# A head's outputs as one group, and its key-value sums in three groups, in the gated linear attention of a diffusion step

## The chip, the cores and the metric

The kernel runs on one core of one Trainium2 chip. The metric is device microseconds of one execution. The engines that matter are TensorE (PE, with its weight loads shown apart as PEld), VectorE (DVE), ScalarE (ACT), GpSimd (POOL) and SyncE (SP), which work side by side and wait for one another through semaphores.

## The reference, cut to what matters

One step of a two-layer model on 640 tokens (512 latent, 128 context), 1024 wide. Layer 0 mixes tokens with gated linear attention of four heads, layer 1 with differential softmax attention; a SwiGLU network follows each. Only the four heads of layer 0 are touched here. For one head, with chunks of 64 tokens (ten in all), forward and backward:

```
b = cumsum(log_a)                       # log_a from a gate, per chunk
q_d = q * exp(b);  k_d = k * exp(-b);  k_end = k * exp(b_last - b)
A  = mask(q_d @ k_d.T);  o_intra = A @ v
dS = k_end.T @ v                        # one per chunk and direction
S_in, S_final = scan(S -> exp(b_last) * S + dS)
o  = o_intra + q_d @ S_in               # both directions are added, then normed
```

The mixer projects h with one large matrix into q, k, v and r, and the output o is normed, multiplied by silu(r) and projected again.

## The kernel before

**Units and periods.** TensorE works through layer 0 in periods p = 0 to 3, one for each head. A period has six projection units (`gla_unit`, 0 to 5: q, k, two halves of v, two halves of r). A unit is eight slices, k = 0 to 7, and each slice is six matmuls of 320 columns in `tile_products` (L669: high and low parts of weights and activations, two token halves). All six units accumulate in `acc[0]`, so a unit begins when ScalarE has read the one before. Small pieces of work of the heads stand between slices, in an order written out by hand in `gla_period` of each engine. Work that finishes head p-1 stands in period p.

**The small pieces.** `gates` (L823) makes two gate products Z0 and Z1; `scores` (L842) the masked-to-be products A0 and A1; `five` (L832) five transposes; `kv_sums` (L869) the dS of some chunks, with a contraction of 64 rows; `gla_ada` (L704) one block of a conditioning map, with 32 output columns for each weight. `outputs` makes o: for each tile t of 128 tokens one attention product (L884, all 128 rows and columns) and the state products (L887), which write 64 output partitions each: four for a latent tile, two for the context tile t = 4. Tiles 0 to 3 are the group Oa and tile 4 is the group Ob. In the trace an fp32 matmul of these pieces is two MATMUL records, so that a latent tile shows 2 records of L884 and 8 of L887.

**Three buffers in a ring.** All results of small pieces go through three PSUM buffers (called work, side and acc in the profile), taken in turn in the order of `GLA_RING`. The piece at place i takes the buffer of the piece at place i-3, and `gla_begin` waits until that one has been read out. The places that matter: Z0 is 1, Z1 is 2, Oa is 3 and Ob is 4, so Oa takes the buffer of AD2 and Ob that of Z0. Z0 and Z1 are read by ScalarE (`gate_read`, L1388). ScalarE's order at the start of a period is: the read of unit 0 (`q_read`, L1426, which needs the whole unit), then Z1, then Z0.

**Order around the change in period p on TensorE.** AD2 of head p-1; slices 0 to 5 of unit 0; `gates(p)`; slices 6 and 7 of unit 0; Oa of head p-1; unit 1; Ob of head p-1; unit 2; and further on, after unit 4: OT0 (transposes of o, which `o_gate` on VectorE reads, L2184), KE0, DB0 (dS of four chunks), AD1, DB1, two slices of unit 5, DF0, two slices, A0, DF1, the rest of unit 5, OT1, DX. After the last period, head 3's AD2, Oa and Ob follow one another. VectorE adds the dS into the states (`states`, L2135), and copies o out (`o_copy`, L2149).

Of the kernel before, what the change touches and what calls it, by code (L numbers as in the profile page):

```python
# [20 lines left out]
P = 128  # L21
# [4 lines left out]
NT = T // P  # L26
# [5 lines left out]
GH, DK, DV = 4, 128, 256  # L32
RANK, TAU = 16, 16.0
CH = 64
# [36 lines left out]
def program(nc, x_prompt, x_sample, state_f, state_b, cache_k, cache_v, c, c_ctx, w_ada, b_ada, g_mix, g_ffn,  # L71
# [3 lines left out]
    with ctx:  # L75
# [257 lines left out]
        def state_out(d, n):  # L333
            if n >= SCH:
# [8 lines left out]
        bufs = [b.rearrange("p b n -> p (b n)") for b in buf2]  # L343
        NB = len(bufs)
        GLA_RING = [("AD2", -1), ("Z0", 0), ("Z1", 0), ("Oa", -1), ("Ob", -1), ("AD0", 0), ("VT0", 0), ("KE1", 0),
                    ("A1", 0), ("VT1", 0), ("OT0", -1), ("KE0", 0), ("DB0", 0), ("AD1", 0), ("DB1", 0), ("DF0", 0),
                    ("A0", 0), ("DF1", 0), ("OT1", -1), ("DX", 0)]
        GLA_END = {name: b for name, b in (("AD3", 0), ("OT0", 0), ("OT1", 1), ("AT", 1))}
        gla_turns = [(name, p + off) for p in range(GH + 1) for name, off in GLA_RING if 0 <= p + off < GH]
        gla_turns = [(name, h) for name, h in gla_turns if h < GH - 1 or name not in GLA_END]  # L350
# [11 lines left out]
        def gla_done(h, name):  # L362

            b, _, n = gla_place[name, h]
            return gla_mm[b], n + 1
# [297 lines left out]
        def _(pe):  # L663
# [143 lines left out]
            def gla_begin(h, name):  # L807

                b, n, _ = gla_place[name, h]
                if n:  # L810
                    pe.wait_ge(gla_free[b], n)
                elif b == 0:
                    pe.wait_ge(xn_ready, KD)
                return bufs[b]
# [43 lines left out]
            def kv_sums(h, name):  # L858
                if not gla_live(h):
                    return  # L860
                for d in range(2):
                    if any(d == part for part, _ in KV[name]):
                        pe.wait_ge(*gla_freed(h, f"KE{d}"))
                for j in range(2):
                    pe.wait_ge(*gla_freed(h, f"VT{j}"))
                out = gla_begin(h, name)
                for i, (d, n) in enumerate(KV[name]):
                    rows = slice(n % 2 * CH, n % 2 * CH + CH)
                    mm = pe.matmul(out[:, kv_cols(i, n)], k_end[rows, d, n // 2, :], v_tok[rows, n // 2, :],  # L869
                                   start=True, stop=True)  # L870
                mm.then_inc(gla_done(h, name)[0], 1)

            def outputs(h, part):
                if not gla_live(h):
                    return
                name = ("Oa", "Ob")[part]
                pe.wait_ge(attn_ready, h + 1)
                for d in range(2):
                    pe.wait_ge(*kv_step(h, d, NDS - 1))
                out = gla_begin(h, name)  # L880
                for t in (range(4) if part == 0 else (4,)):
                    r = slice(t % 4 * DV, t % 4 * DV + DV)
                    inter = [(d, cc) for d in range(2) for cc in range(2) if state_in(d, 2 * t + cc) is not None]
                    pe.matmul(out[:, r], attn[:, t * P:(t + 1) * P], v_tok[:, t, :], start=True, stop=False,  # L884
                              skip_group_check=True)
                    for i, (d, cc) in enumerate(inter):
                        mm = pe.matmul(out[cc * CH:(cc + 1) * CH, r],  # L887
                                       q_d[d][:, t * P + cc * CH:t * P + (cc + 1) * CH],
                                       state_in(d, 2 * t + cc), start=False, stop=(i == len(inter) - 1),
                                       skip_group_check=True)  # L890
                mm.then_inc(gla_done(h, name)[0], 1)

            def o_turn(h, j):
                if not gla_live(h):
# [4 lines left out]
            def gla_ada(h, j):  # L899
                if not gla_live(h):  # L900
                    return
                ada_sums(ada_of(h, j), gla_begin(h, f"AD{j}")).then_inc(ada_mm, 4)

            def gla_unit(h, u, a, b):
                if not gla_live(h) or (h == 0 and u == 0):
                    return
                pair, slot = 3 * h + u // 2, u % 2
                if a == 0:
                    pe.wait_ge(lo_ready, unit(pair, slot) + 1)
                    pe.wait_ge(acc_free[1 - slot], pair + slot)  # L910
                for k in range(a, b):
                    mm = tile_products(slot, k, KD, h_hi_k, h_lo_k, acc[0])
                    if k == KD - 1:
                        mm.then_inc(unit_mm, 1)
# [29 lines left out]
            def gla_period(p):  # L944
                gla_ada(p - 1, 2)
                gla_unit(p, 0, 0, 6)
                gates(p)
                gla_unit(p, 0, 6, 8)
                outputs(p - 1, 0)
                gla_unit(p, 1, 0, 8)  # L950
                outputs(p - 1, 1)
                gla_unit(p, 2, 0, 8)
                gla_ada(p, 0)
                gla_unit(p, 3, 0, 2)
                v_turn(p, 0)
                gla_unit(p, 3, 2, 6)
                k_end_turn(p, 1)
                gla_unit(p, 3, 6, 8)
                scores(p, 1)
                gla_unit(p, 4, 0, 5)  # L960
                v_turn(p, 1)
                gla_unit(p, 4, 5, 8)
                o_turn(p - 1, 0)
                k_end_turn(p, 0)
                kv_sums(p, "DB0")
                gla_ada(p, 1)
                kv_sums(p, "DB1")
                gla_unit(p, 5, 0, 2)
                kv_sums(p, "DF0")
                gla_unit(p, 5, 2, 4)  # L970
                scores(p, 0)
                kv_sums(p, "DF1")
                gla_unit(p, 5, 4, 8)
                o_turn(p - 1, 1)
                kv_sums(p, "DX")
# [16 lines left out]
                gla_period(p)  # L992
            h = GH - 1
            gla_ada(h, 2)
            outputs(h, 0)
            outputs(h, 1)
            first_out(0, 0, KD - 2)
            gla_ada(h, 3)
            first_out(1, 0, 2)
# [883 lines left out]
        def _(dve):  # L1883
# [231 lines left out]
            def states(h, name):  # L2115
                if not gla_live(h):
                    return
                dve.wait_ge(*gla_done(h, name))
                dve.wait_ge(st_in, 32 * (h + 1))
                if h:  # L2120
                    for part in ("Oa", "Ob"):
                        dve.wait_ge(*gla_done(h - 1, part))
                    for d in range(2):
                        if (d, 8) in KV[name] or (d, 9) in KV[name]:
                            dve.wait_ge(st_out[d], 16 * h)
                src = gla_buf(h, name)
                for i, (d, n) in enumerate(KV[name]):
                    step = {"0": 0, "1": 4, "X": 8}[name[-1]] + (0 if name == "DX" else i)
                    if step:
                        dve.wait_ge(*kv_step(h, d, step - 1))  # L2130
                    before = state_in(d, n)
                    if before is None:
                        op = dve.tensor_copy(state_out(d, n), src[:, kv_cols(i, n)])
                    else:
                        op = dve.scalar_tensor_tensor(out=state_out(d, n), in0=before, scalar=decay[:, d, n:n + 1],  # L2135
                                                      in1=src[:, kv_cols(i, n)], op0=ALU.mult, op1=ALU.add)
                    op.then_inc(kv_step(h, d, step)[0], 1)
# [76 lines left out]
            def gla_period(p):  # L2214
                k_ended(p, 1)
                k_decayed(p, 0)
                o_variance(p - 1)
                q_decayed(p, 1)
                unit_split(p, 4)
                v_copy(p, 0)  # L2220
                k_ended(p, 0)
                q_decayed(p, 0)
                masked(p, 1)
                o_norm(p - 1)
                unit_split(p, 5)
                v_copy(p, 1)
                o_gate(p - 1, 0)
                states(p, "DB0")
                gla_ada(p, 1)
                states(p, "DB1")  # L2230
                states(p, "DF0")
                masked(p, 0)
                states(p, "DF1")
                unit_split(p + 1, 0)
                mask_sum(p)
                o_gate(p - 1, 1)
                states(p, "DX")
                unit_split(p + 1, 1)
                gla_ada(p, 2)
                unit_split(p + 1, 2)  # L2240
                o_copy(p, 0)
                unit_split(p + 1, 3)
                o_copy(p, 1)
                log_decay(p + 1, 0)
                log_decay(p + 1, 1)
                scan(p + 1, 1)
                gla_ada(p + 1, 0)
                scan(p + 1, 0)
                k_decayed(p + 1, 1)
# [495 lines left out]
```

## Time and profile before

| what | value |
|---|---|
| time, median of 3 runs | 1724.14 us (1723.69 to 1724.33) |
| span of the profiled execution, first to last instruction | 1722.5 us |
| own time of the profiled execution | not given beside its span; the timed runs are 1.2 to 1.9 us over it |
| PE busy | 1683.0 us, 98% |
| DVE busy, ACT busy | 877.7 us (51%), 676.7 us (39%) |
| PE's share of the chain that ended last | 94% |
| mean granted clock | 0.994 |

The span is read against the times: what lies around it is the same for both kernels. The periods of the four heads lie between 62 and 317 us of the span. In the timelines below, rows that follow one another on a line are merged: "x8" is eight records, the first number is the start of the first, the second the time in which at least one of them ran. Matmuls overlap their neighbours, so the time that a piece takes is the distance from its start to the start of the next piece.

### The profile page before, as it was taken

Reading aid. Unit: us, or ns where it says so; the run is one execution under the profiler, and the core shown is the slowest. Engines: PE = TensorE matmul, PEld = TensorE weight load, DVE = VectorE, ACT = ScalarE, POOL = GpSimd, SP = SyncE. Lnnn points to the kernel's source line nnn. Section 1 sums busy time; section 2 is a strip of 40 time slices with the busy share of each in tenths; the row PEclk is TensorE's granted clock in tenths of the full one; section 3 lists DMA queues with packets and bytes.
Section 4 is the critical chain, followed back from the end, with each engine's and each line's share of the span. In section 5 each row is a group of like instructions: output and inputs, shape, how many; then the busy total and the mean of one; then the engine's idle time right before and its main releaser. Section 6 shows DMA issues by size and latency. Waiting matters only on the chain.

```text
span 1722.5 us, 28029 instructions
## 1 busy us (share of the span) xinstructions
PE 1683.0 (98%) x11500; PEld 1585.5 (92%) x11500; DVE 877.7 (51%) x1429; ACT 676.7 (39%) x1034; POOL 97.4 (6%) x147
## 2 busy tenths in 40 slices
PE   6999999999999999999999999999999999999997
PEld 4878878799999999999989999988999999999997
DVE  5447446564434233444457787786744433344333
ACT  4534534343222112222347777785522221222222
POOL 1111111100000000000000000000000000000000
PEclk9999999999999999999999999999999999999999
DMA  9544544423333232323222222213222222222321
GB/s 311 166 147 147 159 157 135 156 74 110 123 123 97 63 110 76 121 82 86 66 66 79 64 73 62 76 44 98 85 74 73 78 84 62 70 73 73 91 68 61
DMA packets 228439, 170.62 MB, mean 99 GB/s; under 512 B 8724, under 2 KB 209079, under 8 KB 228343
## 3 DMA queue, kind: packets, MB, share of 16 engines
q1 hardware_dynamic: 214262, 120.36, 24.0%
q0 software_dynamic: 14080, 48.90, 8.4%
q8 instruction: 70, 1.15, 0.3%
q14 instruction: 27, 0.21, 0.0%
HBM read 160.32 MB, written 4.72 MB: 96 GB/s over the span
## 4 chain that ended last, share of the span: by engine, by line
PE 94%; DVE 3%; ACT 1%; issue 1%; DMA 1%; SPq 0%; POOL 0%; DVEq 0%; ACTq 0%; POOLq 0%
PE acc L669 79%; PE side L1156 2%; PE side L1201 1%; PE acc L1201 1%; PE side L704 1%; PE work L1130 1%; PE work L704 1%; PE side L887 1%; DVE x L2262 0%; PE acc L869 0%; PE acc L704 0%; PE acc L921 0%; PE side L869 0%; DVE h_lo L2277 0%; PE acc L1156 0%
## 5 line engine op out<-in xcount | busy, mean ns | idle before, releaser
L669 PE MATMUL acc<-h_hi,w_hi 128*128 128x320 f32 x2414 | 567.6, 316 | 6.8 <-DVE w_lo L1887 1.6
L669 PE MATMUL acc<-h_lo,w_hi 128*128 128x320 f32 x2414 | 553.1, 310 | 0.0
L669 PE MATMUL acc<-h_hi,w_lo 128*128 128x320 f32 x2414 | 553.0, 310 | 0.0
L669 PEld LDWEIGHTS acc<-h_hi,w_hi 128*128 128x128 f32 x2414 | 402.9, 189 | 38.3 <-issue 24.8
L669 PEld LDWEIGHTS acc<-h_hi,w_lo 128*128 128x128 f32 x2414 | 408.1, 189 | 0.0
L669 PEld LDWEIGHTS acc<-h_lo,w_hi 128*128 128x128 f32 x2414 | 406.9, 189 | 0.0
L1291 ACT ACTIVATE w_hi<-w_raw 128x1024 fp32r<-128x1024 f32 (+4 forms) x186 | 204.5, 1099 | 363.4 <-PE acc L669 354.1
L1887 DVE TENSOR_TENSOR w_lo<-w_raw,w_hi 128x1024 fp32r<-128x1024 f32 (+4 forms) x186 | 238.1, 1280 | 199.2 <-ACT w_hi L1291 197.0
L2322 DVE COPY shift_w<-acc 128x2 f32<-128x2 f32 x88 | 14.0, 159 | 299.9 <-PE acc L669 299.8
L669 PE MATMUL acc<-hid_hi,w_hi 128*128 128x320 f32 x704 | 160.9, 310 | 0.0
L669 PE MATMUL acc<-hid_hi,w_lo 128*128 128x320 f32 x704 | 160.5, 309 | 0.0
L669 PE MATMUL acc<-hid_lo,w_hi 128*128 128x320 f32 x704 | 160.2, 309 | 0.0
L1588 ACT ACTIVATE hid_hi<-hid_f 128x640 fp32r<-128x640 f32 (+1 forms) x44 | 32.6, 740 | 303.4 <-DVE hid_f L2341 303.4
L669 PEld LDWEIGHTS acc<-hid_lo,w_hi 128*128 128x128 f32 x704 | 117.9, 188 | 0.0
L669 PEld LDWEIGHTS acc<-hid_hi,w_hi 128*128 128x128 f32 x704 | 117.7, 188 | 0.0
L669 PEld LDWEIGHTS acc<-hid_hi,w_lo 128*128 128x128 f32 x704 | 117.6, 188 | 0.0
L2262 DVE SCALAR_TENSOR_TENSOR x<-acc,mods,x 128x320 f32<-128x320 f32 x153 | 57.6, 432 | 100.3 <-PE acc L669 100.2
L576 POOL DMA_DIRECT2D a_raw<-in_w_ada_dram x80 | 57.8, 725 | 549.0 <-PE side L704 395.0
L2348 DVE TENSOR_TENSOR hid_lo<-hid_f,hid_hi 128x640 fp32r<-128x640 f32 (+1 forms) x44 | 36.3, 825 | 42.6 <-ACT hid_hi L1588 42.6
L2341 DVE SCALAR_TENSOR_TENSOR hid_f<-up_n,shift_w,silu_g 128x512 f32<-128x512 f32 x88 | 44.7, 550 | 3.5 <-ACT silu_g L1585 0.4
L1585 ACT ACTIVATE silu_g<-gate_n,shift_w 128x512 f32<-128x512 f32 x88 | 44.0, 547 | 4.5 <-DVE gate_n L2323 4.5
L1303 ACT ACTIVATE sq<-x 128x640 f32<-128x640 f32 x28 | 20.4, 732 | 48.0 <-DVE x L2262 45.8
(393 smaller groups left out, 1680.1 us busy)
## 6 DMA issues: line engine op xcount, KB each, us to landing
a_raw<-in_w_ada_dram POOLq DMA_DIRECT2D x80, 512.0 KB, 6.1
w_raw<-in_w_ffn_gate_dram SPq DMA_DIRECT2D x44, 512.0 KB, 3.8
w_raw<-in_w_ffn_up_dram SPq DMA_DIRECT2D x44, 512.0 KB, 3.8
w_raw<-in_w_ffn_down_dram SPq DMA_DIRECT2D x32, 704.0 KB, 4.5
w_raw<-in_w_gla_in_dram SPq DMA_DIRECT2D x24, 512.0 KB, 3.9
w_raw<-in_w_diff_qkv_dram SPq DMA_DIRECT2D x24, 512.0 KB, 4.0
a_left<-in_w_ada_dram SPq DMA_DIRECT2D x8, 512.0 KB, 9.6
a_right<-in_w_ada_dram SPq DMA_DIRECT2D x8, 512.0 KB, 9.6
```

What stands on the lines that cost most here:

```text
L576: pool.dma_start(a_raw[q][:, :, :], wl[:, 2 * q:2 * q + 2, bass.ds(b % AB * 512, 512)])\
L669: mm = pe.matmul(out[:, s, 0:HALF + s * more], w[slot][:, k * P:(k + 1) * P], a(k)[:, s * HALF:(s + 1) * HALF + s * more], start=(k == 0 a ...
L704: mm = pe.matmul(out[q * CG:(q + 1) * CG, 0:512], cond_at(2 * q + j, place), a_raw[q][:, j, :], start=(b == lo and j == 0), stop=(b == hi ...
L1156: mm = pe.matmul(outs[m], qq[h % 2][rows, cols], kk[h % 2][rows, keys], start=(n == 0), stop=(n == 2))
L1201: mm = pe.matmul(out[:, 0:2 * P], vv[h % 2][:, t, :], wt[pp][:, t, :], start=(t == 0), stop=(t == SK // P - 1))
L1291: act.activation(w_hi[slot][:, 0:kt * P], w_raw[slot][:, 0:kt * P], ACT.Copy).then_inc(hi_ready, 1)
L1585: op = act.activation(silu_g[:, a:b], gate_n[:, a:b], ACT.Silu, bias=shift_w[:, 0, v:v + 1])
L1588: act.activation(hid_hi[:, bass.ds(i, 1), :].rearrange("p a n -> p (a n)"), hid_f[:, :], ACT.Copy).then_inc(hidh_ready, 1)
L1887: dve.tensor_tensor(w_lo[slot][:, 0:kt * P], w_raw[slot][:, 0:kt * P], w_hi[slot][:, 0:kt * P].bitcast(F32), ALU.subtract).then_inc(lo_rea ...
L2262: op = dve.scalar_tensor_tensor(out=xk[:, lo:hi], in0=src[:, half, lo - half * HALF:hi - half * HALF], scalar=mods[:, one, v], in1=xk[:, l ...
L2341: op = dve.scalar_tensor_tensor(out=hid_f[:, a:b], in0=up_n[:, a:b], scalar=shift_w[:, 1, v:v + 1], in1=silu_g[:, a:b], op0=ALU.add, op1=A ...
L2348: dve.tensor_tensor(dst, hid_f[:, :], up_part, ALU.subtract).then_inc(hidl_ready, 1)
```

## The change

`outputs(h)` now issues one group. It waits for the buffers of both Oa and Ob, issues the five attention products of the head one after another, then the state products of all five tiles, and signals Oa after tile 3 and Ob after tile 4. It stands where Oa stood; the place of Ob after unit 1 is empty. DB1 now follows DB0 directly and AD1 comes after both; DF1 follows DF0 directly, after four slices of unit 5, and A0 comes after both. VectorE's order and the ring follow this: DB1 is now at place 13 and takes the buffer of OT0 (place 10). The places of Z0, Z1, Oa and Ob in the ring stay.

```diff
-                    ("A1", 0), ("VT1", 0), ("OT0", -1), ("KE0", 0), ("DB0", 0), ("AD1", 0), ("DB1", 0), ("DF0", 0),
-                    ("A0", 0), ("DF1", 0), ("OT1", -1), ("DX", 0)]
+                    ("A1", 0), ("VT1", 0), ("OT0", -1), ("KE0", 0), ("DB0", 0), ("DB1", 0), ("AD1", 0), ("DF0", 0),
+                    ("DF1", 0), ("A0", 0), ("OT1", -1), ("DX", 0)]
...
-            def outputs(h, part):
+            def outputs(h):
...
-                out = gla_begin(h, name)
-                for t in (range(4) if part == 0 else (4,)):
-                    r = slice(t % 4 * DV, t % 4 * DV + DV)
+                outs = [gla_begin(h, name) for name in ("Oa", "Ob")]
+
+                def place(t):
+                    return outs[t // 4][:, t % 4 * DV:t % 4 * DV + DV]
+                for t in range(NT):
+                    pe.matmul(place(t), attn[:, t * P:(t + 1) * P], v_tok[:, t, :], start=(t % 2 == 0), stop=False,
+                              skip_group_check=True)
+                for t in range(NT):
                     inter = [(d, cc) for d in range(2) for cc in range(2) if state_in(d, 2 * t + cc) is not None]
-                    pe.matmul(out[:, r], attn[:, t * P:(t + 1) * P], v_tok[:, t, :], start=True, stop=False,
-                              skip_group_check=True)
                     for i, (d, cc) in enumerate(inter):
-                        mm = pe.matmul(out[cc * CH:(cc + 1) * CH, r],
+                        mm = pe.matmul(place(t)[cc * CH:(cc + 1) * CH, :],
...
-                mm.then_inc(gla_done(h, name)[0], 1)
+                    if t >= 3:
+                        mm.then_inc(gla_done(h, "Oa" if t == 3 else "Ob")[0], 1)
...
                 gla_unit(p, 0, 6, 8)
-                outputs(p - 1, 0)
+                outputs(p - 1)
                 gla_unit(p, 1, 0, 8)
-                outputs(p - 1, 1)
                 gla_unit(p, 2, 0, 8)
...
                 kv_sums(p, "DB0")
+                kv_sums(p, "DB1")
                 gla_ada(p, 1)
-                kv_sums(p, "DB1")
-                gla_unit(p, 5, 0, 2)
+                gla_unit(p, 5, 0, 4)
                 kv_sums(p, "DF0")
-                gla_unit(p, 5, 2, 4)
+                kv_sums(p, "DF1")
                 scores(p, 0)
-                kv_sums(p, "DF1")
                 gla_unit(p, 5, 4, 8)
...
-            outputs(h, 0)
-            outputs(h, 1)
+            outputs(h)
...
                 states(p, "DB0")
+                states(p, "DB1")
                 gla_ada(p, 1)
-                states(p, "DB1")
                 states(p, "DF0")
+                states(p, "DF1")
                 masked(p, 0)
-                states(p, "DF1")
```

## Rows read from the trace of the kernel before

**Rows 1.** The profile's page, part 1: busy time and share of each engine.
```profile
PE 1683.0 (98%) x11500; PEld 1585.5 (92%) x11500; DVE 877.7 (51%) x1429; ACT 676.7 (39%) x1034; POOL 97.4 (6%) x147
```
**Rows 2.** Stretch of period 1: length, PE busy, granted clock, DMA share, GB/s.
```profile
104.00:173.00 69.00, 69.00 (x481) 1.00 0.44 145
```
**Rows 3.** Timeline of PE: start, busy us; head 0's outputs, and head 2's first row.
```profile
111.73 0.59 PE L884 MATMUL work<-v_tok,attn 128*128 128x256 f32 x2
112.25 1.08 PE L887 MATMUL work<-state,q_d 128*64 128x256 f32 x8
113.26 0.70 PE L884 MATMUL work<-v_tok,attn 128*128 128x256 f32 x2
...
114.91 0.70 PE L884 MATMUL work<-v_tok,attn 128*128 128x256 f32 x2
...
118.19 0.56 PE L669 MATMUL acc<-h_hi,w_hi 128*128 128x320 f32 x2
118.59 0.46 PE L669 MATMUL acc<-h_lo,w_hi 128*128 128x320 f32 x2
118.88 0.46 PE L669 MATMUL acc<-h_hi,w_lo 128*128 128x320 f32 x2
...
125.34 0.59 PE L884 MATMUL side<-v_tok,attn 128*128 128x256 f32 x2
125.86 0.65 PE L887 MATMUL side<-state,q_d 128*64 128x256 f32 x4
126.47 0.54 PE L669 MATMUL acc<-h_hi,w_hi 128*128 128x320 f32 x2
126.85 0.46 PE L669 MATMUL acc<-h_lo,w_hi 128*128 128x320 f32 x2
...
248.69 0.59 PE L884 MATMUL side<-v_tok,attn 128*128 128x256 f32 x2
```
**Rows 4.** Timeline of PE: key-value sums DB1 of head 0.
```profile
88.73 1.13 PE L869 MATMUL side<-v_tok,k_end 64*128 64x256 f32 x8
89.79 0.56 PE L669 MATMUL acc<-h_hi,w_hi 128*128 128x320 f32 x2
```
**Rows 5.** Timeline of DVE: the read of the first o transpose, period 1.
```profile
153.27 0.88 DVE L2184 SCALAR_TENSOR_TENSOR o_buf<-side,vecs,r_s 128x640 f32<-128x640 f32 x1 [2.36 <-PE side L832]
```
**Rows 6.** The page's DMA issues: queue, count, KB each, us to landing.
```profile
a_raw<-in_w_ada_dram POOLq DMA_DIRECT2D x80, 512.0 KB, 6.1
```
**Rows 7.** Timeline of ACT: reads of unit 0 and Z0; head 2's Z0 last.
```profile
112.01 0.70 ACT L1426 ACTIVATE q_t<-acc 128x640 f32<-128x640 f32 x1 [9.61 <-PE acc L669]
...
113.28 0.80 ACT L1388 ACTIVATE za<-side,vecs 128x640 f32<-128x640 f32 x1
...
250.24 0.80 ACT L1388 ACTIVATE za<-acc,vecs 128x640 f32<-128x640 f32 x1
```
**Rows 8.** Timeline of ACT: the read of unit 1 in period 0.
```profile
58.27 0.70 ACT L1426 ACTIVATE k_t<-acc 128x640 f32<-128x640 f32 x1 [1.46 <-PE acc L669]
```
**Rows 9.** Timeline of PE: matmuls after a pause, with its length and releaser.
```profile
59.12 0.53 PE L669 MATMUL acc<-h_hi,w_hi 128*128 128x320 f32 x2 [0.89 <-ACT k_t L1426]
...
336.29 0.41 PE L669 MATMUL acc<-h_hi,w_hi 128*128 128x320 f32 x1 [1.59 <-DVE w_lo L1887]
...
886.49 0.47 PE L1156 MATMUL side<-kk_hi,q_hi 64*128 64x512 f32 x1 [2.65 <-DVE kk_lo L2486]
...
1164.64 0.54 PE L1156 MATMUL side<-kk_hi,q_hi 64*128 64x512 f32 x1 [2.81 <-ACT w_map L1716]
```
**Rows 10.** Stretches behind three pauses: busy time by engine, then granted clock.
```profile
335.50:338.90 3.40, 2.61 (x17) 2.61 (x18) 2.59 (x5) 1.93 (x3) 0.00 (x0) 1.00 0.30 84
...
891.90:895.30 3.40, 3.40 (x14) 3.40 (x14) 0.32 (x2) 1.76 (x7) 0.00 (x0) 0.50 0.02 5
...
1165.00:1168.40 3.40, 3.38 (x18) 2.93 (x15) 3.24 (x8) 1.82 (x3) 2.45 (x4) 0.50 0.69 187
1168.40:1171.80 3.40, 3.40 (x26) 3.39 (x26) 3.33 (x5) 1.53 (x3) 0.98 (x2) 1.00 0.91 308
```

More of the change, by code:

```diff
@@ L871, in kv_sums @@
                 mm.then_inc(gla_done(h, name)[0], 1)
-            def outputs(h, part):
+            def outputs(h):
                 if not gla_live(h):
                     return
-                name = ("Oa", "Ob")[part]
                 pe.wait_ge(attn_ready, h + 1)
```

## The prediction

> **What bounds the kernel now.** I read the page's busy shares first: TensorE is busy for 98% of the span, VectorE for half of it, ScalarE for less [rows 1]. Then the stretches by head: in period 1 TensorE is busy for all 69 us of 69, at a granted clock of 1.00, which is 2.4 GHz [rows 2]; the other periods look the same. So in this stage nothing but TensorE's own stream sets the end, and a microsecond gained or lost there moves the end by a microsecond. Third, the timeline of TensorE around the outputs, to see what a change of matmul shape costs in that stream; and last the timeline of ScalarE at the same place, because the diff makes the outputs wait for a buffer that ScalarE reads. "Faster" and "slower" mean over 0.2%, 3.4 us, about what a measurement of this kernel can tell from no change.
>
> **Outputs, the gain.** A latent tile runs in a loop from 113.26 to 114.91, 1.65 us, for two attention records and eight state records [rows 3]. How much of that is streaming? Eight state records are busy for 1.08 us and four for 0.65 [rows 3]: four more, which run as two pairs side by side, take 0.43, so 0.215 a pair. An attention record streams the same 256 columns; I take 0.215 for it too, an estimate from that row (0.52 from the first attention row to the state products is two of these and 0.09). A tile then streams for 2 x 0.215 + 4 x 0.215 = 1.29, and 0.36 is the price of going from full-width products to half-width ones and back. The first projection row behind the outputs is slowed as well: 0.40 and 0.38 to the next row where 0.29 is usual [rows 3].
> Before, a head pays 118.19 - 111.73 = 6.46 for Oa, 126.47 - 125.34 = 1.13 for Ob, and 0.11 + 0.09 in the slowed rows: 7.79 [rows 3]. After, it pays 10 attention records and 18 state pairs, 28 x 0.215 = 6.02, and one change there and back, 0.36 (its slowed row is in that): 6.38. That saves 1.41 a head; head 3, whose Oa and Ob follow one another, loses four of five changes just so. Four heads: 5.6 us.
>
> **Key-value sums, the gain.** DB1 takes 89.79 - 88.73 = 1.06 for eight records, which as four pairs stream for 0.86 [rows 3, 4]. Behind DB0 it pays the 0.86 alone: 0.20 saved. DF1 behind DF0 saves the same 0.20, and the slowed projection row behind it, 0.10, goes, while A0 keeps one change beside it. That is 0.5 a head, 2.0 us in all. AD1 and A0 only move.
> What the move makes wait: DB1 now takes OT0's buffer, whose read lasts 0.88 us and starts as the transposes end [rows 5]. KE0's five transposes and DB0's 0.86 stand between, over 1 us; I cost it at nothing, and 3 x 0.88 = 2.6 us if that cover were gone. AD1 ends 0.86 us later, and with it starts the load for AD2, which lands 6.1 us after its issue [rows 6]. Eight slices of unit 5, each three rows of 0.29 [rows 3], lie before AD2, 7.0 us, and DF0, DF1, A0, OT1 and DX besides, so this too is hidden; the load waits in GpSimd's queue for AD1 alone, and SyncE's queue for the weights is not touched. VectorE's states of DF1 come before A0's mask instead of after it, the same work in sum, and the outputs that need it come only in the next period.
>
> **Outputs, the new wait.** Before, Ob took Z0's buffer a whole unit after Z0 was made. Now the group starts where Oa started, and the wait for both buffers stands in front of its first matmul. ScalarE reads unit 0 at 112.01, then Z1, then Z0 at 113.28, which ends at 114.08 [rows 7]. It cannot start sooner, since unit 0 ends just before the group. TensorE resumed 0.15 us after the end of the read in the one plain case (58.27 + 0.70 = 58.97, then 59.12) [rows 8, 9]; so the group starts at 114.23 instead of 111.73, 2.50 us later. Behind the waiting matmul stands all of TensorE's queue; unit 1, which needs only ScalarE's read of unit 0, had been covered by Oa. For head 2 it is 250.24 + 0.80 + 0.15 - 248.69 = 2.50 again [rows 3, 7]. Heads 0, 1 and 2 pay it, 7.5 us; head 3's outputs come after the last gates and don't.
> Bounds: with no hand-over at all it is 7.05; with a first matmul slowed by 0.1 each time, 7.8. The gains, taken from rows of the same instructions, may be 0.5 off either way. Gain and pause cancel: 7.6 - 7.5 = 0.1 us faster, between 1.1 faster and 0.7 slower.
>
> **The clock, a second price of the pause.** After a pause of 1.59 us the granted clock stayed at 1.00; after one of 2.65 us it was still 0.50 (1.2 GHz) at 891.9 to 895.3, and after one of 2.81 us it was 0.50 for 3.4 us and then 1.00 again [rows 9, 10]. The new pause is at least 114.23 - 112.01 = 2.2 us long, since unit 0 had ended when its read began [rows 7], about 2.3 as the profile counts; that is nearer to the pauses after which the clock fell. A stretch of 3.4 us at 0.50 gets 14 matmuls done where 26 pass at 1.00 [rows 10]: 12/26 of 3.4 us, 1.57 us, is lost. Three falls cost 4.7 us, none costs 0; I take three, as the nearer rows say.
> The Trainium skill ("TensorE: Matmul & The Clock Gate", Seeing it yourself) warns that the recorded clock events have been found unreliable on this chip. By that the 0.50 need not be real, and the sum would stay at 0.1 us faster. Here the count of matmuls nearly halves where the record says 0.50 [rows 10], so the record stands.
> The skill's "TensorEngine Tiling (Array Packing)", Key Properties, says that a change of tiling mode drains TensorE, and the clock-gate page (Step-by-step) gives a drain about 128 cycles: 0.053 us at 2.4 GHz, an estimate. By it the two changes of a tile would cost 0.11 us, not 0.36, the gains would shrink to a third, and the kernel would be some 5 us slower still, near 1734. The row has 0.36, and it decides.
>
> **Sum.** The profiled span is 1722.5 us; the runs have 1723.69 to 1724.33, median 1724.14, so 1.6 us lie around the span and are not touched. -5.6 - 2.0 + 7.5 + 4.7 = +4.6 us: 1728.7 us.
>
> **The rivals.**
> *One or two falls of the clock* (0.28). The pause of 2.3 us lies between 1.59, which cost nothing, and 2.65, so it may bring a fall in some heads only. -0.1 + 1.6 to 3.1: 1725.6 to 1727.2 us, within the 0.2%.
> *The clock holds* (0.10). Then the gain and the pause cancel and 1724.0 us is left. For it: the pause of 1.59. Against it: the two longer ones.
> *The pause is covered* (0.10). If Z0's buffer were free at 111.73, or TensorE could do the five attention products before it waited, the gain of 7.6 us would stand: 1716.5 us, faster. It decides by the length of the pause: under (7.6 - 3.4)/3 = 1.4 us, with the clock kept, the change is over 0.2% faster. For it: only the state product of tile 4 needs Z0's buffer early on, and ScalarE idles for 9.61 us before the read of unit 0 [rows 7]. Against it: the wait stands before the first product, and ScalarE's order keeps Z0 third.
> *Long falls* (0.10). The clock stays at 0.50 for twice as long, as after 886.49 [rows 9, 10]: 3.1 us a head, 1733.3 us.
> *Three falls*, the forecast, has 0.42.
>
> **How the numbers follow.** The forecast's own range is 1727.5 to 1729.9 (the bounds of gain and pause), all but a sliver slower by over 3.4 us. Slower: 0.42 + 0.09 of the long falls + 0.03 of two falls with a small miss = 0.54. Same: 0.25 + 0.10 + 0.01 = 0.36. Faster: 0.10. The range for 8 in 10 goes from 1723.0, the lower bound of the clock that holds, to 1731.0, which leaves out most of the covered pause and of the long falls.
>
> **What would show it.** In the profile after: the five attention products as one row of ten records, some 2.2 us, the state products as one of 36, some 4 us; a pause of 2.3 us before the first in periods 1 to 3, ended by ScalarE's L1388, and none in head 3; DB1 without a change before it. Granted clock 0.50 for about 3.4 us behind each pause. It is wrong if no pause stands there, if the clock behind it is 1.00, or if a new pause shows before DB1 or AD2.

## The result: slower by half a per cent, and the profile after

The changed kernel takes 1732.37 us (median of five runs, 1731.11 to 1732.44), the kernel before 1724.14 us (1723.12 to 1725.00); the ratio is 1.0048, 95% interval 1.0037 to 1.0059. The forecast was 1728.7 us in a range up to 1731.0: slower was right, but the forecast had only 4.6 of the 8.2 us, and the time lies over its range.

The profiled run has a span of 1730.5 us, 8.0 more than before. First, who waited in the heads' stage (60 to 350 us of the span), in the view of TensorE's waits: engine and line that waited, releaser, us in total, times, longest.

```profile
PE acc L669 <- ACT k_t L1426: 3.8, 4, 1.0
PE acc L884 <- ACT za L1388: 2.3, 1, 2.3
PE side L884 <- ACT za L1388: 2.3, 1, 2.3
PE work L884 <- ACT za L1388: 2.3, 1, 2.3
PE acc L669 <- DVE w_lo L1887: 1.6, 1, 1.6
PE work L832 <- DVE a_row L2198: 0.9, 1, 0.9
```

Three lines are the forecast pauses for Z0's read. The first line is not in the forecast: four waits of a projection unit for ScalarE's read of the unit before (k_t); one of them, in period 0, was there before (59.12 in [rows 9]), three are new. The last line is new as well. The 1.6 us for `w_lo` was there before, at 336.29 [rows 9].

The timeline of TensorE after, head 0's outputs, answers to [rows 3]:

```profile
111.67 0.45 PE L669 MATMUL acc<-h_hi,w_lo 128*128 128x320 f32 x2
114.45 3.22 PE L884 MATMUL work<-v_tok,attn 128*128 128x256 f32 x8 [2.34 <-ACT za L1388]
117.46 1.06 PE L884 MATMUL side<-v_tok,attn 128*128 128x256 f32 x2
118.45 3.67 PE L889 MATMUL work<-state,q_d 128*64 128x256 f32 x32
121.96 0.60 PE L889 MATMUL side<-state,q_d 128*64 128x256 f32 x4
122.49 0.56 PE L669 MATMUL acc<-h_hi,w_hi 128*128 128x320 f32 x2
...
129.33 0.45 PE L669 MATMUL acc<-h_hi,w_lo 128*128 128x320 f32 x2
130.75 0.53 PE L669 MATMUL acc<-h_hi,w_hi 128*128 128x320 f32 x2 [0.97 <-ACT k_t L1426]
```

The pause has the 2.3 us that was forecast. Behind it ten attention records take 114.45 to 118.45, 4.0 us instead of 2.2. The state products run at their pace. At 130.75, where Ob used to stand in front of unit 2, TensorE waits for 0.97 us.

ScalarE's timeline beside it, which answers to [rows 7]:

```profile
112.24 0.70 ACT L1426 ACTIVATE q_t<-acc 128x640 f32<-128x640 f32 x1 [9.61 <-PE acc L669]
...
113.51 0.80 ACT L1388 ACTIVATE za<-side,vecs 128x640 f32<-128x640 f32 x1
...
129.90 0.70 ACT L1426 ACTIVATE k_t<-acc 128x640 f32<-128x640 f32 x1 [4.12 <-PE acc L669]
```

The stretches behind the three pauses, and one more after the first. After the bounds and the length stand the busy times of PE, PEld, DVE, ACT and POOL with their instructions, then the granted clock, the DMA share and GB/s.

```profile
115.00:118.40 3.40, 3.40 (x9) 2.27 (x7) 1.23 (x1) 3.37 (x4) 0.00 (x0) 0.50 0.00 0
118.40:121.80 3.40, 3.40 (x33) 2.27 (x34) 0.00 (x0) 0.16 (x1) 0.00 (x0) 1.00 0.53 154
186.70:190.10 3.40, 3.40 (x10) 2.65 (x8) 1.23 (x1) 3.37 (x5) 0.00 (x0) 0.50 0.00 0
258.40:261.80 3.40, 3.40 (x8) 2.75 (x9) 1.23 (x1) 3.37 (x5) 0.00 (x0) 0.50 0.00 0
```

The clock fell to 0.50 (1.2 GHz) behind each. The key-value sums, which answer to [rows 4], went as forecast; two groups follow one another with 0.97 us for the first, and AD1 has no wait:

```profile
86.62 1.14 PE L869 MATMUL acc<-v_tok,k_end 64*128 64x256 f32 x8
87.59 1.03 PE L869 MATMUL work<-v_tok,k_end 64*128 64x256 f32 x8
88.55 1.92 PE L704 MATMUL side<-a_raw,cond 128*32 128x512 f32 x16
```

To compare kernels without what happens elsewhere in the layer stack I take the heads' stage by two rows: the first projection row behind AD0 in period 0, and the row behind the wait for `w_lo` in the output projection. After, with the wait before OT0 in head 3 between them:

```profile
68.98 0.42 PE L669 MATMUL acc<-h_hi,w_hi 128*128 128x320 f32 x1
...
335.83 0.73 PE L832 MATMUL work<-ident,o_tok 128*128 128x128 f32 x5 [0.92 <-DVE a_row L2198]
...
346.61 0.56 PE L669 MATMUL acc<-h_hi,w_hi 128*128 128x320 f32 x2 [1.59 <-DVE w_lo L1887]
```

Before, the first of these rows is at 68.17 (the row below), the last at 336.29 [rows 9]: 268.1 us, against 277.6 after, 9.5 us more. Outside this stage the two spans differ by chance of the execution: 0.8 us more at the start, and 2.4 us less between the pauses at 886.49 and 1164.64 [rows 9], which stand at 896.82 and 1172.62 after. The clock is at 0.50 there for 6.8 us before and for 3.4 us after. Over all twelve profiles that were taken this stretch lasts 275.1 us where the clock does not fall in it, 275.8 to 276.6 where it is at 0.50 for 3.4 us, and 277.6 to 278.2 where it is for 6.8, whatever was done to the heads.

```profile
68.17 0.56 PE L669 MATMUL acc<-h_hi,w_hi 128*128 128x320 f32 x2
```

The same stage in every kernel that was run, and the times beside it (us; the ratio is to the kernel before on the same chip). Within the stage the clock fell three times in the change, twice in run 2 and not once in the other profiles.

| kernel | stage against before | median | before | ratio, 95% interval |
|---|---|---|---|---|
| the change | +9.5 | 1732.37 | 1724.14 | 1.0048 [1.0037, 1.0059] |
| 1: key-value sums alone | -2.4 | 1722.05 | 1724.02 | 0.9988 [0.9979, 0.9997] |
| 2: before, with the wait alone | +11.1 | 1732.88 | 1724.02 | 1.0052 [1.0038, 1.0066] |
| 3: change, pause filled | +4.2 | 1728.64 | 1724.02 | 1.0027 [1.0017, 1.0038] |
| 4: change, gates read first | -3.3 | 1725.26 | 1724.02 | 1.0007 [0.9998, 1.0016] |
| 5: the same, periods 1 to 3 | -3.3 | 1720.77 | 1723.43 | 0.9981 [0.9972, 0.9990] |
| 6: change, wait behind tile 3 | -0.9 | 1721.61 | 1723.43 | 0.9994 [0.9985, 1.0003] |
| 7: change, tile 4 back | -6.0 | 1717.53 | 1723.43 | 0.9970 [0.9959, 0.9981] |
| 8: group cut in two | -6.9 | 1717.29 | 1723.43 | 0.9962 [0.9948, 0.9976] |
| 9: before, Ob moved alone | +3.6 | 1727.39 | 1723.33 | 1.0024 [1.0013, 1.0034] |
| 10: group cut, OT0 later | -7.6 | 1717.19 | 1723.33 | 0.9961 [0.9947, 0.9974] |

### The profile page after: what moved, and what is told of

It is laid out like the page before. It is cut to its first block, busy times and chain, and to the rows that moved or that the text cites. A ratio compares the mean times of both kernels' runs of the same rounds, so it can differ in the third digit from the quotient of the medians.

```text
span 1730.5 us, 28021 instructions
## 1 busy us (share of the span) xinstructions
PE 1681.5 (97%) x11500; PEld 1590.9 (92%) x11500; DVE 877.5 (51%) x1429; ACT 677.8 (39%) x1034; POOL 97.7 (6%) x147
## 4 chain that ended last, share of the span: by engine, by line
PE 93%; DVE 3%; ACT 2%; issue 1%; DMA 1%; SPq 0%; POOL 0%; DVEq 0%; ACTq 0%; POOLq 0%
PE acc L669 78%; PE side L1156 2%; PE side L1201 1%; PE side L704 1%; PE acc L1201 1%; PE work L1130 1%; DVE x L2262 0%; PE side L889 0%; PE acc L704 0%; PE work L704 0%; PE acc L869 0%; PE acc L924 0%; DVE h_lo L2277 0%; PE acc L1156 0%; PE side L884 0%
```

## The experiments

The theory after the result was a ledger: savings of matmul shapes as forecast, minus a pause, minus a fall of the clock, minus the new wait before unit 2. Its rivals were that the grouped products are slower in themselves, or that the key-value groups bring the loss. From run 5 on the theory is called the cover theory, which gives the wait before unit 2 its reason: Ob had stood in the time in which TensorE would have waited for ScalarE's read of unit 1 in any case.

**1. Key-value sums alone**: the kernel before with the ring, the order of DB1, AD1, DF0, DF1 and A0 and VectorE's order of the change, and its old outputs.

```diff
                 kv_sums(p, "DB0")
+                kv_sums(p, "DB1")
                 gla_ada(p, 1)
-                kv_sums(p, "DB1")
```

> Only the key-value part of the change (DB1 behind DB0, DF1 behind DF0); outputs as in the kernel before. Ledger theory (every change of matmul shape that goes away saves what the rows before showed, no new wait): 0.5 us a head, 2.1 us in all, 1722.0 us; the profile shows the heads' stage 2.0 to 2.2 us shorter and no wait of TensorE in it. Rival (the slow-down comes from the key-value groups, by DB1's wait for OT0's buffer or by AD2's later load): 1725 us or more, with a wait before DB1 or AD2.

The stage is 2.4 us shorter, 0.6 us in each head, and no wait stands before DB1 or AD2. The rival that lays the loss on this half falls.

**2. The wait alone**: the kernel before, nothing grouped.

```diff
+                if part == 0 and gla_live(h + 1):
+                    pe.wait_ge(*gla_freed(h + 1, "Z0"))
                 out = gla_begin(h, name)
```

> The kernel before, in which Oa of heads 0 to 2 waits for the read of Z0 as well; nothing is grouped. Ledger theory: a pause of 2.5 us in three periods, 7.5 us, and a fall of the clock behind each, 1.5 us apiece, 4.6 us: 1736.2 us; no wait before unit 2, since Ob still stands there. Rival (the clock fell because of the long row of grouped products, not because of the pause): 7.5 us alone, 1731.6 us, granted clock 1.00 behind the pauses. Rival (the pause is harmless, the grouping is slow): 1724 to 1726 us.

TensorE's waits in 60 to 350 us, three of its lines, and the stretches behind the three pauses:

```profile
PE work L886 <- ACT za L1390: 2.4, 1, 2.4
PE acc L886 <- ACT za L1390: 2.4, 1, 2.4
PE side L886 <- ACT za L1390: 2.4, 1, 2.4
```
```profile
116.60:120.00 3.40, 3.40 (x14) 1.45 (x14) 1.23 (x1) 3.20 (x4) 0.00 (x0) 0.50 0.00 0
188.30:191.70 3.40, 3.11 (x11) 1.35 (x11) 1.14 (x1) 3.38 (x5) 0.00 (x0) 0.50 0.00 0
259.90:263.30 3.40, 2.13 (x12) 1.08 (x12) 0.16 (x1) 3.38 (x6) 0.00 (x0) 1.00 0.11 39
```

The wait alone makes the stage 11.1 us longer, so grouping isn't what is slow. The pauses are alike, but the clock fell behind two of three. The periods got longer by 4.3, 4.1 and 2.7 us: the pause is worth 2.7 us here, a fall some 1.5. The median was 3.3 us under the expectation. The stage has about 1.1 us of that (11.1 where 12.1 was expected), as one fall is missing. Where the rest lies is not shown: the profiled execution has no fall at 899 us, where before has a long one, but at 1734.4 us it is the longest of the five runs.

**3. The pause filled**: the changed kernel; five attention products that nobody uses run before the wait for Ob's buffer.

```diff
-                outs = [gla_begin(h, name) for name in ("Oa", "Ob")]
+                outs = [gla_begin(h, "Oa")]
+                for t in range(5 if gla_live(h + 1) else 0):
+                    pe.matmul(outs[0][:, 0:DV], attn[:, t * P:(t + 1) * P], v_tok[:, t, :], start=True, stop=True,
+                              skip_group_check=True)
+                outs.append(gla_begin(h, "Ob"))
```

> The changed kernel, in which TensorE makes five attention products that nobody uses (into Oa's buffer, written over afterwards) before it waits for Z0's read in heads 0 to 2, so that it is busy for about 2.15 of the 2.5 us. Ledger theory: the group starts when it did, the clock stays at 1.00, and only the falls go: 4.6 us less than the changed kernel, 1727.8 us. Rival (the clock falls by itself in these products): 1732 us with granted clock 0.50 there.

The timeline of TensorE, head 0: the idle products, then the real ones.

```profile
111.04 2.32 PE L881 MATMUL work<-v_tok,attn 128*128 128x256 f32 x10
113.44 1.99 PE L888 MATMUL work<-v_tok,attn 128*128 128x256 f32 x8
115.28 0.59 PE L888 MATMUL side<-v_tok,attn 128*128 128x256 f32 x2
115.80 3.67 PE L893 MATMUL work<-state,q_d 128*64 128x256 f32 x32
```

The stretch in which the real group begins, with the granted clock at 1.00:

```profile
113.40:116.80 3.40, 3.36 (x20) 2.53 (x22) 1.18 (x1) 3.38 (x4) 0.00 (x0) 1.00 0.03 12
```

The real group starts 2.40 us after the first idle product, so the delay is nearly the same; its attention products take 113.44 to 115.80, 2.36 us instead of 4.0. From ScalarE's read of unit 1 in period 1 to the same read in period 2 it is 67.88 us in run 1, which has the same key-value sums and the old outputs, 70.18 here and 71.95 in the change. The period grows by 2.30 us where the change has 4.07: a fall costs 1.8 us, and it is the idleness of TensorE that brings it, not the products.

**4 and 5. Gates read first**: the changed kernel; ScalarE reads Z1 and Z0 before unit 0, in all periods (4) and in periods 1 to 3 (5, shown).

```diff
-                q_read(p)
+                if p == 0:
+                    q_read(p)
                 gate_read(p, 1)
                 gate_read(p, 0)
+                if p:
+                    q_read(p)
```

> The changed kernel with ScalarE's order turned round: it reads Z1 and Z0 before it reads unit 0. Ledger theory: no pause before the group and no fall of the clock, 7.5 + 4.6 us less than the changed kernel, 1720.3 us; unit 2 still waits 1.1 us in three periods for ScalarE's read of unit 1, since nothing stands between the units. Rival (the grouped products are slower in themselves): 1726 us or more although the pause is gone.

> The changed kernel; in periods 1 to 3 alone ScalarE reads Z1 and Z0 before unit 0. Cover theory (Ob had stood in the shadow of ScalarE's read of unit 1, so taking it away from there frees nothing): no pause and no fall, and yet the heads' stage gains only 0.2 us a head on the outputs of heads 0 to 2, 0.3 us in head 3 and 2.3 us from the key-value sums, 3.2 us less than the kernel before, 1720.8 us where that has 1724.0. Ledger theory as first put (1.4 us a head): 7.5 us less, 1716.5 us.

Run 4 missed by 5 us: in period 0 no outputs stand between units 0 and 1, and unit 1 now waited 2.3 us for the later read of unit 0, with the clock at 0.50 behind it, some 4 us in all before the stage as measured begins (period 0 begins well before the 62 us that were named ahead of the prediction: its unit 2 starts at 59.12 [rows 9]). From there on runs 4 and 5 are the same, -3.3 us, as the cover theory says and not -7.5 as the forecast's savings alone would. A ledger that books the wait before unit 2 as a loss, as the expectation of run 4 did, comes to nearly the same sum; what the cover theory adds is why the wait is there, and run 9 tests that. Run 5, ScalarE and then TensorE in period 1:

```profile
110.77 0.79 ACT L1388 ACTIVATE za<-side,vecs 128x640 f32<-128x640 f32 x1
...
112.07 0.70 ACT L1426 ACTIVATE q_t<-acc 128x640 f32<-128x640 f32 x1 [0.52 <-PE acc L669]
```
```profile
111.79 1.89 PE L884 MATMUL work<-v_tok,attn 128*128 128x256 f32 x8
...
118.08 0.56 PE L669 MATMUL acc<-h_hi,w_hi 128*128 128x320 f32 x2
...
126.34 0.53 PE L669 MATMUL acc<-h_hi,w_hi 128*128 128x320 f32 x2 [0.97 <-ACT k_t L1426]
```

The pause is gone and the clock holds. The whole group takes 118.08 - 111.79 = 6.29 us, about the forecast 6.38; Oa alone took 6.46. But from unit 1 to unit 2 it is 126.34 - 118.08 = 8.26 us, and before, with Ob in between, 126.47 - 118.19 = 8.28 [rows 3]. Taking Ob away from there gave back nothing.

**6. The wait behind tile 3**: the changed kernel; Ob's buffer is awaited only after the attention products of tiles 0 to 3.

```diff
                 for t in range(NT):
+                    if t == 4:
+                        outs.append(gla_begin(h, "Ob"))
                     pe.matmul(place(t), attn[:, t * P:(t + 1) * P], v_tok[:, t, :], start=(t % 2 == 0), stop=False,
```

> The changed kernel, in which the wait for Ob's buffer stands behind the eight attention records of tiles 0 to 3 instead of before them. Ledger theory: the pause shrinks from 2.5 to 0.8 us and the clock holds, 1.7 + 1.7 us in each of three periods: 10.3 us less than the changed kernel, 1722 us. Rival (the clock falls in the grouped products whatever the pause): 1727 us, granted clock 0.50 in them.

The one row with the wait, and the stretch behind it:

```profile
113.59 0.70 PE L886 MATMUL side<-v_tok,attn 128*128 128x256 f32 x2 [0.52 <-ACT za L1390]
```
```profile
113.50:116.90 3.40, 3.31 (x28) 2.12 (x30) 1.13 (x1) 3.38 (x5) 0.00 (x0) 1.00 0.01 2
```

A pause of 0.52 us costs no clock. The stage is 10.4 us shorter than the change, of which some 5 are the pause and 5 the clock: the forecast terms hold in both sizes. Against before it gains nothing that the times can tell.

**7. Tile 4 back**: the changed kernel, with tiles 0 to 3 as one group and tile 4 after unit 1.

```diff
-                outputs(p - 1)
+                outputs(p - 1, 0)
                 gla_unit(p, 1, 0, 8)
+                outputs(p - 1, 1)
```

> The changed kernel, but only tiles 0 to 3 are one group; tile 4 (Ob) stands after unit 1 as in the kernel before. Cover theory: no pause, no fall, no wait before unit 2; three loops of 0.36 us go in each head, 1.05 us, some of head 3's is lost before OT0: 3.5 + 2.3 us less than the kernel before, 1718.2 us where that has 1724.0. Rival (grouping itself brings nothing): 2.3 us less, 1721.7 us.

The period gets shorter by 1.04 us before unit 1 and by nothing elsewhere in the outputs, which is three loops of 0.36 to within 0.04; the stage is 6.0 us shorter than before. This is the same grouping as in run 5 but for one tile, put where it is free: 2.8 us better. In this profile a pause of 2.64 us far behind the heads, which has its like before at 886.49 [rows 9], was followed by a clock of 1.00:

```profile
881.61 0.46 PE L1159 MATMUL side<-kk_hi,q_hi 64*128 64x512 f32 x1 [2.64 <-DVE kk_lo L2489]
```
```profile
885.00:888.40 3.40, 3.40 (x28) 3.09 (x26) 0.98 (x4) 3.40 (x10) 0.00 (x0) 1.00 0.42 128
```

**8. The group cut in two**: attention products of tiles 0 to 3 where Oa stood; the fifth one and all state products after unit 1; ScalarE reads unit 1 before it squares the outputs.

```diff
...
+                gla_begin(h, ("Oa", "Ob")[part])
+                for t in (range(4) if part == 0 else (4,)):
+                    pe.matmul(place(t), attn[:, t * P:(t + 1) * P], v_tok[:, t, :], start=(t % 2 == 0), stop=False,
+                              skip_group_check=True)
+                if part == 0:
+                    return
                 for d in range(2):
                     pe.wait_ge(*kv_step(h, d, NDS - 1))
...
-                outputs(p - 1)
+                outputs(p - 1, 0)
                 gla_unit(p, 1, 0, 8)
+                outputs(p - 1, 1)
...
                 gate_exp(p, 1)
-                o_squares(p - 1, 0)
                 k_read(p)
...
+                gate_log(p, 1)
+                o_squares(p - 1, 0)
                 o_squares(p - 1, 1)
-                gate_log(p, 1)
```

> The changed kernel, but the group is cut in two: the attention products of tiles 0 to 3 where Oa stood, and the fifth one and all state products after unit 1; ScalarE reads unit 1 before it squares the outputs. Cover theory: both of ScalarE's reads are covered, so the whole 1.4 us a head comes in for heads 0 to 2, 0.3 in head 3, 2.3 from the key-value sums: 6.8 us less than the kernel before, 1717.2 us where that has 1724.0. Rival (the later outputs delay the norm and the scores of the next head): a new wait before OT0 or KE1 and 1720 us or more.

TensorE's timeline, head 0:

```profile
111.35 1.89 PE L882 MATMUL work<-v_tok,attn 128*128 128x256 f32 x8
112.89 0.64 PE L669 MATMUL acc<-h_hi,w_hi 128*128 128x320 f32 x2
...
120.12 0.59 PE L882 MATMUL side<-v_tok,attn 128*128 128x256 f32 x2
120.64 3.67 PE L891 MATMUL work<-state,q_d 128*64 128x256 f32 x32
...
124.67 0.56 PE L669 MATMUL acc<-h_hi,w_hi 128*128 128x320 f32 x2
```

Both reads are covered, and the full 1.4 us a head comes in: the stage is 6.9 us shorter, with no new wait before KE1 and the 0.9 us before OT0 as in the change. At 0.9962 [0.9948, 0.9976] it beats both kernels; run 7 lies within its interval.

**9. Ob moved alone**: the kernel before, nothing grouped, with the order of ScalarE of run 5 so that no pause arises.

```diff
                 outputs(p - 1, 0)
+                outputs(p - 1, 1)
                 gla_unit(p, 1, 0, 8)
-                outputs(p - 1, 1)
```

> The kernel before with nothing grouped: Ob of heads 0 to 2 is moved from behind unit 1 to directly behind Oa, and in periods 1 to 3 ScalarE reads the gates before unit 0, so that no pause arises there. Cover theory: Ob's 1.2 us now stand in front of unit 1, and unit 2 still begins no sooner, because it waits as long for ScalarE's read of unit 1: 1.2 us a head, 3.6 us more than the kernel before, with three waits of about 1 us before unit 2. Rival (Ob's place is free to choose, a microsecond of TensorE's work costs the same everywhere): no change, and no such wait.

TensorE's waits in 60 to 350 us, the line that is new:

```profile
PE acc L669 <- ACT k_t L1426: 2.9, 3, 1.0
```

The stage is 3.6 us longer, 1.2 us in each of three periods. In period 1 unit 1 starts at 119.41, 1.2 us later than before, and unit 2 waits its 0.97 us all the same. The same products at another place cost 1.2 us more: the cover theory's term by itself.

**10. OT0 one slice later** in head 3, on top of run 8.

```diff
-            first_out(1, 0, 2)
+            first_out(1, 0, 3)
             o_turn(h, 0)
             o_turn(h, 1)
-            first_out(1, 2, KD - 2)
+            first_out(1, 3, KD - 2)
```

> The group cut in two as in the run before (attention products of tiles 0 to 3 at Oa's place, the rest after unit 1), and in head 3 the transposes of the outputs stand one slice (0.88 us) later in the first output projection. Cover theory: the 0.9 us wait before OT0 shrinks to nothing, the heads' stage gains 0.9 us more: 7.6 us less than the kernel before. Rival (the chain behind OT0 to the last slices of the projection ends last): the wait only moves behind, no gain.

TensorE's waits in 60 to 350 us, all lines:

```profile
PE acc L669 <- DVE w_lo L1891: 1.6, 1, 1.6
PE acc L669 <- ACT k_t L1430: 0.9, 1, 0.9
```

The wait before OT0 is gone (the second line is the one in period 0, which before has too), and the stage is 0.7 us shorter than in run 8. The times (1717.19 and 1717.29) can't tell the two apart. Against before it is the shortest stage that was found.

## Why the prediction was wrong

**What held.** The pause: 2.34 us as the profile counts, forecast 2.3; run 3 prices it at 2.5 us a period, as forecast (2.30 plus the 0.2 that the group itself gains there, by run 5). The clock: it fell three times, for 1.8 us each (4.07 - 2.30), where 1.57 was forecast from the one stretch with 14 matmuls; the other stretch at 0.50 in [rows 10] has 18, and would have given some 1.0. The key-value sums: 2.4 us, where 2.0 was forecast, and no wait behind them (run 1). The price of a matmul's change of shape, 0.36 us a loop, is borne out by runs 5, 7 and 8. Of the two rules of the Trainium skill that were weighed: the doubt about recorded clock events ("TensorE: Matmul & The Clock Gate", Seeing it yourself) isn't borne out here, since filling the pause, with the record at 1.00, gave back 1.8 us a period. That a change of tiling mode drains the array ("TensorEngine Tiling (Array Packing)", Key Properties) agrees in so far as a change has a price; but there and back it costs 0.36 us here, not twice the 0.053 us that the prediction estimated from the drain in the skill's "TensorE: Matmul & The Clock Gate", Step-by-step, and no run shows that a drain is what costs it.

**The step that failed** is "Four heads: 5.6 us", the gain of the outputs. I took "a microsecond gained or lost there moves the end by a microsecond" for every place in TensorE's stream, because TensorE showed no idle time. Ob's 1.13 us were no such place. The row that I had not read is ScalarE's read of unit 1 in period 1 of the kernel before:

```profile
125.62 0.70 ACT L1426 ACTIVATE k_t<-acc 128x640 f32<-128x640 f32 x1 [3.72 <-PE acc L669]
```

It ends at 126.32, and with the hand-over of 0.15 us that I used for the pause itself, unit 2 can't start before 126.47; it started at 126.47 [rows 3]. Ob stood wholly in the shadow of that read and cost nothing. I had written of what Oa covered and not asked the same of Ob. The sign of it stood in [rows 9]: in period 0, where no Ob follows unit 1, unit 2 waits 0.89 us for this very read, and I took only the hand-over from that row. So heads 0 to 2 gain 0.2 us each instead of 1.41 (run 5), and run 9 shows the missing 1.2 us alone.

**The second miss is in head 3**, where Oa and Ob always stood together. The group saves 1.41 us there, but OT0 comes 1.1 us later than TensorE could do it (0.92 us of wait as the profile counts): its buffer is AD3's, which VectorE reads behind the norm of the outputs.

```profile
335.02 0.67 DVE L2198 TENSOR_TENSOR a_row<-a_row,work 128x512 f32<-128x512 f32 x1
```

This read ends at 335.69, and OT0 starts at 335.83. Shortening the work before a chain on the other engines moved TensorE's wait to that chain's end; 0.3 us is left.

**The sum by measured terms**, for the stage: pauses 3 x 2.5 = 7.5, falls 3 x 1.77 = 5.3, key-value sums -2.4, outputs of heads 0 to 2 -0.6, head 3 -0.3: +9.5, and 9.5 was measured. The forecast's +4.6 books 4.7 us too much as the outputs' gain, 3.6 in heads 0 to 2 and 1.1 in head 3; the clock cost 0.6 more and the key-value sums gave 0.4 more than forecast. In the profiled pair the difference between 9.5 and the 8.0 of the spans lies outside the stage, in the falls of the clock there; for the medians that is an inference. The forecast's own narrow range, 1727.5 to 1729.9, does not follow from its bounds either, which give 1727.7 to 1729.5; the measured time lies over both.

**The rivals.** The clock fell each time, so none of the rivals on the clock came true; the covered pause was made in runs 5, 7 and 8, and only with a piece of the outputs back behind unit 1 (runs 7 and 8) does it approach the 7.6 us that I gave it. No rival of mine was a cover that the change takes away from another wait; that was the one that counted.

**Open.** Why the clock fell behind two of three like pauses in run 2, and behind a pause of 2.65 us before but not behind one of 2.64 in run 7. The length of a pause alone doesn't settle it: in the twelve profiles the pause at this last place is 2.40 to 2.78 us long, and the clock fell behind nine of them, 2.40 among these, and not behind 2.41, 2.57 and 2.64. This moves single runs by 1.8 us and more.

## What to carry to other kernels

A fully busy engine isn't the same as a stream in which every piece costs its time: before you count a piece as a gain, look at what the next piece waits for, and whether it starts exactly one hand-over after another engine's end. Here each boundary between units that share an accumulator had room for a piece of some 1.1 us, as long as the wait for the read of the accumulator; group the small matmuls, but leave such a piece at each boundary, and cut the group there if need be. Put the wait for a buffer in front of the first instruction that writes that buffer and no earlier: that alone was worth 10 us here.

## What the hardware showed unexpectedly

Behind pauses of 2.3 to 2.8 us the granted clock fell to 0.50 in most cases and stayed at 1.00 in others (rows of runs 2 and 7); behind the pauses of 0.5 and 1.6 us that are shown it was 1.00. A pause that costs 2.5 us of waiting thus cost 4.3 in the change, and products that nobody reads, run in the pause, gave 1.8 us of it back.
